# Hybrid decoder block on 8 cores: the first half of the key and value map goes first, on x without its root

## The edit

The first key and value chunk moves to the front of the order, the second behind convolution block 5. The first comes in three transfers, each with the parts of x (near and far) and the gain that go with its weight blocks; they land in slots 0 and 13. Both chunks multiply h_raw, which now has all 256 tokens. The mean squares by token come out of PSUM bank 5 after block 5, from two products with two columns each; their inverse roots, one number for each token (on partitions), are the scale of the copies of keys and values out of PSUM. The filler products are gone, the scaling of far x by GpSimd too, and the tables of taps and tap products are laid out anew. The load of x_own is issued ahead of the attn_out chunks, not ahead of the gate chunks.

```diff
-ORDER = ([("conv", c) for c in range(KC - 2)] + [("kv", n) for n in range(2)] + [("q", n) for n in range(4)]
+ORDER = ([("kv", 0)] + [("conv", c) for c in range(KC - 2)] + [("kv", 1)] + [("q", n) for n in range(4)]
...
-FILL = 5
...
-TAP_STEPS = {2: 8, 3: 8, 4: 8, 5: 6, 6: 4, 7: 5, 8: 4, 10: 1, 11: 4, 12: 1, 13: 6, 14: 6, 15: 6, 16: 6, 17: 6, 18: 6, 19: 5}
+TAP_STEPS = {3: 8, 4: 8, 5: 8, 6: 6, 7: 7, 8: 6, 10: 2, 11: 4, 12: 2, 13: 6, 14: 6, 15: 6, 16: 6, 17: 6, 18: 6, 19: 3}
...
-PROD_STEPS = {3: 11, 4: 11, 5: 11, 6: 16, 7: 13}
-SUM_STEPS = {6: 0, 7: 1}
+PROD_STEPS = {4: 11, 5: 11, 6: 11, 7: 16, 8: 13}
+SUM_STEPS = {7: 0, 9: 1}
...
+F_X = HN
+F_N1 = F_X + 2 * P
+N_BLOCK = F_N1 + KC
...
+        pieces = [w_raw[slot] for slot in (0, SLOTS - 1)]
+        piece = [t[:, 0:2 * N_BLOCK].rearrange("p (k n) -> p k n", k=2) for t in pieces]
+        kv_piece = [t[:, :, 0:F_X] for t in piece]
+        x_piece = [t[:, :, F_X:F_N1] for t in piece]
+        gain = pieces[0][:, F_N1:N_BLOCK]
+        rs_tok = stat[:, 12:16]
...
-            sp.dma_start(early[:, 0:E_SECOND], x_early[:, 0:E_SECOND]).then_inc(s_early, 16)
-            sp.dma_start(early[:, E_SECOND:], x_early[:, E_SECOND:]).then_inc(s_second, 16)
-            sp.dma_start(w_raw[0][:, CHUNK // 2:], wts[0][:, CHUNK // 2:]).then_inc(s_landed[0], 16)
-            for i in range(1, N_CHUNKS):
-                if i == 2:
+            sp.dma_start(pieces[0][:, 0:N_BLOCK], x_first[:, 0:N_BLOCK]).then_inc(s_early, 16)
+            sp.dma_start(pieces[0][:, N_BLOCK:2 * N_BLOCK], x_first[:, N_BLOCK:]).then_inc(s_next, 16)
+            sp.dma_start(pieces[1][:, 0:2 * N_BLOCK], x_second).then_inc(s_second, 16)
+            sp.dma_start(early[:, :], x_early).then_inc(s_third, 16)
+            sp.dma_start(w_raw[1][:, CHUNK // 2:], wts[1][:, CHUNK // 2:]).then_inc(s_landed[1], 16)
+            for i in range(2, N_CHUNKS):
+                if i == 4:
                     sp.dma_start(x_far[:, :, :], x_rest).then_inc(s_far, 16)
-                if i == AT["gate", 0]:
+                if i == SLOTS - 1:
+
+                    sp.wait_ge(s_used, 1)
+                    sp.wait_ge(s_raw, KC)
+                    sp.wait_ge(s_xsq, 3)
+                    sp.wait_ge(s_xsqf, 2)
+                if i == AT["attn_out", 0]:
                     sp.wait_ge(s_prods, 2)
                     sp.dma_start(x_own[:, :], x).then_inc(s_own, 16)
...
-            pool.wait_ge(s_gained, KC)
-            pool.wait_ge(s_xrs, 2)
-            rs = x_rs[:, 0:HALO].unsqueeze(1).broadcast_to([P, KC, HALO])
-            pool.tensor_tensor(h_t[:, :, 0:HALO], h_far[:, :, :], rs, ALU.mult).then_inc(s_hfar, 1)
...
+            def first_kv():
+
+
+                for k in range(KC // 2):
+                    if k < 3:
+                        pe.wait_ge((s_early, s_next, s_second)[k], 16)
+                    pe.wait_ge(s_raw, k + 1)
+                    for b, t in ((PREV, prev), (OWN, own)):
+                        mm = pe.matmul(ps[:, b, :], h_raw[:, k, t], kv_piece[k // 2][:, k % 2, :], start=k == 0, stop=False)
+                mm.then_inc(s_used, 1)
+
             def first_conv():
-                w = w_raw[0][:, :].rearrange("p (s k n) -> p s k n", s=2, k=KC)
-                pe.wait_ge(s_early, 16)
+                w = w_raw[1][:, :].rearrange("p (s k n) -> p s k n", s=2, k=KC)
+                pe.wait_ge(s_third, 16)
                 for k in range(KC):
-                    if k == KC // 2:
-
-                        constant_products(FILL)
-                        pe.wait_ge(s_second, 16)
                     pe.wait_ge(s_raw, k + 1)
-                    mm = pe.matmul(ps[:, 4, 0:CONV_IN], first_gate[k // 4][:, k % 4, :], h_raw[:, k, :], start=k == 0, stop=k == KC - 1)
+                    mm = pe.matmul(ps[:, 4, 0:CONV_IN], first_gate[:, k, :], h_raw[:, k, HALO:2 * P], start=k == 0, stop=k == KC - 1)
                 mm.then_inc(s_gt0, 1)
-                constant_products(FILL)
-                pe.wait_ge(*landed(0))
+                pe.wait_ge(s_landed[1], 16)
                 for k in range(KC):
-                    if k == 4:
+                    if k == 1:
                         pe.wait_ge(s_xss, 1)
-                        pe.matmul(ps[:, 0, HALO:2 * P], mean_w[:, :], x_ss[:, HALO:2 * P], start=True,
+                        pe.matmul(ps[:, 2, HALO:2 * P], mean_w[:, :], x_ss[:, HALO:2 * P], start=True,
                                   stop=True).then_inc(s_xms, 1)
-                    mm = pe.matmul(ps[:, 5, 0:CONV_IN], w[:, 1, k, :], h_raw[:, k, :], start=k == 0, stop=k == KC - 1)
+                    mm = pe.matmul(ps[:, 5, 0:CONV_IN], w[:, 1, k, :], h_raw[:, k, HALO:2 * P], start=k == 0, stop=k == KC - 1)
                 mm.then_inc(s_used, 1)
...
-                    if n == 2:
+                    if n == 5:
+
+                        pe.wait_ge(s_glu, 4)
                         pe.wait_ge(s_far_ss, 1)
-                        pe.matmul(ps[:, 1, 0:HALO], mean_w[:, :], x_ss[:, 0:HALO], start=True, stop=True).then_inc(s_xms, 1)
+                        for b, t in ((PREV, prev), (OWN, own)):
+                            mm = pe.matmul(ps[:, 5, 2 * b:2 * b + 2], x_ss[:, t], mean_w[:, 0:2], start=True, stop=True)
+                        mm.then_inc(s_xms, 1)
                     if n == KC - 2:
...
                 if kind == "kv":
                     if n == 0:
-
-                        pe.wait_ge(s_hfar, 1)
-                    whole_chunk(i, n, [(PREV, prev), (OWN, own)])
+                        first_kv()
+                    else:
+
+                        pe.wait_ge(s_gained, KC // 2)
+                        whole_chunk(i, n, [(PREV, prev), (OWN, own)], h_raw)
...
             for e in range(2):
-                act.wait_ge((s_early, s_second)[e], 16)
-                act.activation(x_sq[:, e * NEAR // 2:(e + 1) * NEAR // 2], x_near[e], ACT.Square).then_inc(s_xsq, 1)
+                if e == 0:
+                    act.wait_ge(s_early, 16)
+                act.wait_ge((s_next, s_second)[e], 16)
+                act.activation(x_sq[:, e * NEAR // 4:(e + 1) * NEAR // 4], x_piece[e][:, :, HALO:2 * P],
+                               ACT.Square).then_inc(s_xsq, 1)
+            act.wait_ge(s_third, 16)
+            act.activation(x_sq[:, NEAR // 2:NEAR], x_near, ACT.Square).then_inc(s_xsq, 1)
+            for e in range(2):
+                act.activation(x_sq_far[:, e * FAR // 4:(e + 1) * FAR // 4], x_piece[e][:, :, 0:HALO],
+                               ACT.Square).then_inc(s_xsqf, 1)
             act.wait_ge(s_xms, 1)
...
             def far_gained():
                 act.wait_ge(s_far, 16)
-                act.activation(x_sq_far[:, :], x_far[:, :, :], ACT.Square).then_inc(s_xsq, 1)
-                for k in range(KC):
-                    act.activation(h_far[:, k, :], x_far[:, k, :], ACT.Copy,
+                act.activation(x_sq_far[:, FAR // 2:FAR], x_far[:, :, :], ACT.Square).then_inc(s_xsqf, 1)
+                for k in range(KC // 2, KC):
+                    act.activation(h_raw[:, k, 0:HALO], x_far[:, k - KC // 2, :], ACT.Copy,
                                    scale=vec[:, V_N1 + k:V_N1 + k + 1]).then_inc(s_gained, 1)
-            def far_root():
+            def token_roots():
                 act.wait_ge(s_xms, 2)
-                act.activation(x_rs[:, 0:HALO], ps[:, 1, 0:HALO], ACT.Sqrt, bias=eps[:, :]).then_inc(s_xrt, 1)
+                act.activation(rs_tok, ps[:, 5, 0:4], ACT.Sqrt, bias=eps[:, :]).then_inc(s_xrt, 1)
...
             def store_kv():
                 act.wait_ge(*used("kv", 1))
+                act.wait_ge(s_xrs, 2)
                 for b in (PREV, OWN):
-                    act.activation(kv_tok[:, b, :], ps[:, b, :], ACT.Copy).then_inc(s_kv, 1)
+                    act.activation(kv_tok[:, b, :], ps[:, b, :], ACT.Copy, scale=rs_tok[:, 2 * b:2 * b + 1]).then_inc(s_kv, 1)
                 act.wait_ge(s_kv, 2)
...
-                if k % 4 == 0:
-                    dve.wait_ge((s_early, s_second)[k // 4], 16)
-                dve.tensor_scalar(h_raw[:, k, :], x_near[k // 4][:, k % 4, :], early[:, E_N1 + k:E_N1 + k + 1], None,
-                                  ALU.mult).then_inc(s_raw, 1)
-
-
-            dve.wait_ge(s_xsq, 2)
+                if k in (0, 1, 2, 4):
+                    dve.wait_ge((s_early, s_next, s_second, None, s_third)[k], 16)
+                if k < KC // 2:
+                    dve.tensor_scalar(h_raw[:, k, :], x_piece[k // 2][:, k % 2, :], gain[:, k:k + 1], None,
+                                      ALU.mult).then_inc(s_raw, 1)
+                else:
+                    dve.tensor_scalar(h_raw[:, k, HALO:2 * P], x_near[:, k - KC // 2, :], gain[:, k:k + 1], None,
+                                      ALU.mult).then_inc(s_raw, 1)
+
+
+            dve.wait_ge(s_xsq, 3)
             step(dve.tensor_tensor(x_sq[:, 0:NEAR // 2], x_sq[:, 0:NEAR // 2], x_sq[:, NEAR // 2:NEAR], ALU.add))
...
```

(92 more changed lines are left out.)

## What the kernel has to compute

```python
def _rmsnorm(x, g):
    xf = x.astype(jnp.float32)
    y = xf * lax.rsqrt(jnp.mean(xf * xf, axis=-1, keepdims=True) + EPS)
    return (y * g.astype(jnp.float32)).astype(x.dtype)
...
        h = _rmsnorm(x, norm1_g[l])
        proj = h @ w_in[l]
        q, k, v, conv_in, gate_logits = jnp.split(proj, splits, axis=-1)
        q = _partial_rope(_rmsnorm(q, q_norm_g[l]), positions)
        k = _partial_rope(_rmsnorm(k, k_norm_g[l]), positions)
        y_attn = _sliding_window_sink_attention(q, k, v, sinks[l]) @ w_attn_out[l]
        y_conv = _conformer_conv(conv_in, conv_w[l], conv_b[l], conv_norm_g[l],
                                 conv_norm_b[l], w_conv_out[l])
        gates = jax.nn.sigmoid(gate_logits + gate_b[l]).reshape(b, s, N_BRANCH, D_MODEL)
        merged = gates[:, :, 0] * y_attn + gates[:, :, 1] * y_conv
        x = x + merged @ w_out[l]
        hn = _rmsnorm(x, norm2_g[l])
        x = x + jnp.square(jax.nn.relu(hn @ w_up[l])) @ w_down[l]
```

## The kernel as it stood

| | before |
|---|---|
| time, median of 3 runs | 270.87 us (270.56 to 270.88) |
| time of the profiled execution | 270.2 us |
| its span on the slowest core | 268.6 us |
| TensorE busy | 262.6 us (98%) |
| VectorE busy | 165.3 us (62%) |
| ScalarE busy | 88.0 us (33%) |
| GpSimd busy | 7.5 us (3%) |
| moved by DMA | 72.89 MB, 271 GB/s over the span |

### Its profile

How to read it: one execution, slowest core, us unless ns; L and a number is a source line. 1 busy time by engine, 2 the same in 40 slices (tenths; PEclk the granted TensorE clock), 3 DMA queues, 4 the chain that set the end, 5 groups by cost and what they waited for, 6 DMA issues and landing times.

```text
span 268.6 us, 4690 instructions; the slowest of 8 cores (267.3 to 268.6 us)
## 1 busy us (share of the span) xinstructions
PE 262.6 (98%) x1898; PEld 171.4 (64%) x1898; DVE 165.3 (62%) x427; ACT 88.0 (33%) x212; POOL 7.5 (3%) x22
## 2 busy tenths in 40 slices
PE   6899999999999999999999999999999999999995
PEld 6899984445965555444444459999999953333343
DVE  0568797789999998549122020332428598888563
ACT  2235967943578884246100023100000000000040
POOL 2003022000000000000000000000000000000000
PEclk9999999999999999999999999999999999999999
DMA  6999999927999999999999999999989989000002
GB/s 153 369 328 353 331 303 331 293 83 227 317 329 355 332 349 342 348 343 350 345 349 343 311 334 326 340 356 356 326 294 317 307 304 314 17 0 1 0 2 78
DMA packets 10677, 72.89 MB, mean 271 GB/s; under 512 B 1184, under 2 KB 1440, under 8 KB 2208
## 3 DMA queue, kind: packets, MB, share of 16 engines
q1 hardware_dynamic: 10368, 71.35, 79.0%
q10 hardware_dynamic: 288, 1.25, 1.4%
HBM read 72.07 MB, written 0.52 MB: 270 GB/s over the span
## 4 chain that ended last, share of the span: by engine, by line
PE 92%; DMA 2%; DVE 2%; ACT 1%; POOL 1%; issue 0%; ACTq 0%
PE ps L386 36%; PE ps L540 21%; PE ps L577 16%; PE ps L438 8%; PE ps L556 3%; DMA early<-x_early 2%; PE ps L475 2%; PE ps L504 2%; PE ps L413 1%; PE ps L489 1%; PE ps L398 1%; POOL x_sq_far L360 1%; DVE h_t L1002 1%; DVE x_rs L992 0%; PE ps L422 0%; PE ps L524 0%
## 5 line engine op out<-in xcount | busy, mean ns | idle before, releaser
L386 PE MATMUL ps<-w_raw,h_t 128*128 128x512 f32 x128 | 57.1, 598 | 0.0
L540 PE MATMUL ps<-hn_tr,w_raw 128*64 128x128 f32 x1024 | 56.6, 273 | 0.0
L540 PEld LDWEIGHTS ps<-hn_tr,w_raw 128*64 128x64 f32 x1024 | 55.8, 137 | 1.0 <-issue 0.9
L1048 DVE SCALAR_TENSOR_TENSOR y<-glu,early,y 128x128 f32<-128x128 f32 x180 | 51.3, 358 | 0.4 <-ACT y L740 0.4
L386 PEld LDWEIGHTS ps<-w_raw,h_t 128*128 128x128 f32 x128 | 23.6, 190 | 28.8 <-issue 28.5
L577 PE MATMUL ps<-w_raw,a_tr 128*64 128x512 f32 x56 | 27.6, 592 | 0.0
L438 PE MATMUL ps<-h_t,w_raw 128*128 128x158 f32 x192 | 26.4, 298 | 0.0
L577 PE MATMUL ps<-t_buf,forms 128*64 128x512 f32 x56 | 26.3, 592 | 0.0
L438 PEld LDWEIGHTS ps<-h_t,w_raw 128*128 128x128 f32 x192 | 26.0, 190 | 0.5 <-issue 0.5
L1199 DVE TENSOR_TENSOR a_pos<-a_pos,rs_b 128x512 f32<-128x512 f32 x8 | 5.5, 692 | 27.4 <-ACT a_pos L871 27.4
L577 PE MATMUL ps<-w_raw,forms 128*64 128x512 f32 x56 | 21.5, 592 | 0.0
(11 more groups left out here) (168 smaller groups left out, 281.3 us busy)
## 6 DMA issues: line engine op xcount, KB each, us to landing
w_raw<-wts SPq DMA_DIRECT2D x65, 1024.0 KB, 15.4
row<-rows ACTq DMA_DIRECT2D x1, 1096.0 KB, 13.3
early<-x_early SPq DMA_DIRECT2D x1, 733.5 KB, 8.4
early<-x_early SPq DMA_DIRECT2D x1, 576.0 KB, 6.3
w_raw<-wts SPq DMA_DIRECT2D x1, 512.0 KB, 9.2
x_own<-x SPq DMA_DIRECT2D x1, 512.0 KB, 4.7
x_far<-x_rest SPq DMA_DIRECT2D x1, 392.0 KB, 11.6
out<-x SPq DMA_DIRECT2D x1, 256.0 KB, 2.2
```

What stands on the lines that cost most here:

```text
L386: mm = pe.matmul(ps[:, b, :], lhs[:, k, t], w[:, k4, :], start=k == 0, stop=k == KC - 1)
L540: mm = pe.matmul(ps[e * HD:(e + 1) * HD, g % 4, b * P:(b + 1) * P], w[:, k4, c0:c0 + HD], hn_tr[:, k, :], start=k == 0 and b == 0, stop=k ...
L1048: dve.scalar_tensor_tensor(out=y[:, c, :], in0=glu[:, c, j:j + P], scalar=vec[:, V_TAP + c * TAPS + j:V_TAP + c * TAPS + j + 1], in1=y[:, ...
```

## Timing with the edit

The edit saved 0.9% of the run time.

| | before | after |
|---|---|---|
| time, median | 270.76 us (270.56 to 270.88, 4 runs) | 268.25 us (268.05 to 268.64, 4 runs) |
| ratio after / before | | 0.991, 95% interval 0.9893 to 0.9927 |
| span of the slowest core, profiled | 268.6 us | 266.2 us |
| block 1 starts on TensorE, earliest to latest core | 14.57 to 15.85 us | 17.99 to 19.31 us |
| first channel mean on TensorE (behind gate chunk 6), earliest to latest core | 111.42 to 112.80 us | 108.44 to 109.86 us |

What follows compares the result with a forecast made beforehand. TensorE, busy 98% of the span, was taken to bound the kernel. Moving 6.9 us of products for a 4.3 us later first block gains 2.6 us, plus a 0.4 us wait removed: 268.0 us, range 266.8 to 269.6.

Steps and rivals of the forecast that it cites:

- The start of the first product: At the kernel's start: first piece of 388 KB lands at about 6.4 us and TensorE starts at 6.9 us.
- The half pace: First key and value products on TensorE: half pace expected to about 10.3 us, costing 1.7 us.
- Block 1's start: End of the first convolution block on TensorE, put at about 20.2 us against 15.9 before.
- landings stay ahead of their use: Weight stream: data were to land before TensorE needs them; no wait was counted.
- waiting only before its first product and for the far squares: TensorE before the change: busy 98% of the span, its trace showing only these waits, the latter brief.
- VectorE keeping pace: VectorE gets blocks 4.3 us later, must finish 3 us sooner; idle of 2.9 and 1.3 us should cover it.
- Start lost is end lost: Whole kernel: time is won only if the same products end earlier on TensorE; start gain of 2.6 us counted in full.
- the wait for the far squares: TensorE's wait of 0.4 us goes; the token mean squares cost about what the removed one did.

## Review

### Why the prediction was right, and which of its steps were not

The forecast was 268.0 us and 268.25 us was measured. The mechanism held. Several terms were mis-sized by 0.7 to 1 us each, some for the change and some against it, and they nearly cancelled: that the sum came within 0.3 us is in part luck.

**The main cause.** The kernel is bound by TensorE, and at its start TensorE has more time than data: before, the chunk of convolution block 1 landed only at 13.2 to 15.5 us, and up to then there were the 4.6 us of products of block 0 to do. On the slowest core it had landed at 13.4 us and started only at 15.9 us, as block 0's own pieces landed late there (7.0 and 9.6 us) and fillers stood between its products. The change puts 6.9 us of key and value products, whose first operands are small and land early, into this stretch, and takes them out behind convolution block 5. It pays with the extra bytes ahead of block 1, which starts at 19.3 us on the latest core and no longer at 15.9 us. That is 6.9 less 3.5 us, and the removal of a wait of 0.4 us comes on top. What shows it: with the same loads and the same scaling, but the products issued behind block 5, the kernel took 277.06 us, where the kernel before took 270.28 us on the same chip, and its eight cores were 6.3 us slower in the mean than those of the changed kernel. Leaving out the filler products is not the cause by itself: the kernel before without them took 270.52 us, against 270.28 for the one with them, ratio 1.0004 (0.999 to 1.0017), as some of its cores then ran block 0 at half pace. It counts only together with the move. With fillers put back into the changed kernel it took 269.11 us, so about 1 us of the gain hangs on the fillers being gone, which the moved products make possible.

**The start of the first product** was put at 6.9 us and came at 5.3 to 5.9 us, straight behind the warm-up products. The first piece landed at 4.3 us on the slowest core; my estimate of 6.4 us took bytes away from the 7.0 us of the old first transfer at the stream's pace, and the slowest core of before had been served late. On its other cores that transfer had landed at 4.7 to 6.7 us, and on four of them the first products had begun at 5.5 to 5.9 us. One core's landing isn't the kernel's.

**The half pace** was put at 3.4 us of products, a cost of 1.7 us. From the start of the 16 instructions to the next product it was 7.6 us in place of 6.9: 0.7 us lost. On the slowest core of before, the warm-up had ended at half pace and a gap of 1.45 us followed; there the full pace came only after 10 us. With the earlier landing there is no gap, and from about 7.4 us on each instruction starts 0.43 us after the last. I had read the rise as a moment, 10.3 us, and it depends on what TensorE did before. The term was 1.0 us too large, against the change.

**Block 1's start** was put at 20.2 us by these two terms and came at 18.0 to 19.3 us. The key and value half was over at 13.4 us and not at 15.5, which left 1 us of the 2.1 us at block 1 (19.2 us on the slowest core), so the start won 3.6 us from slowest core to slowest core and not 2.6. The step that landings stay ahead of their use was wrong, though: on the four latest cores TensorE waited 0.5 to 0.7 us for block 1's chunk. The memory stream, not the pace of TensorE, is what sets the start of block 1 there. The forecast had also read the kernel before as waiting only before its first product and for the far squares. That holds for its slowest core; on four others TensorE had waited 0.4 to 1.6 us for the same chunk.

**VectorE keeping pace** was the step put at nothing, and it missed by 0.8 us. TensorE came to gate chunk 0 3.9 us earlier than before, but VectorE had its masks only 2.9 us earlier (76.45 against 79.33 us for the last step of the first ones). Before the change the other engines were ahead by little. On the slowest core the first masks were done 0.9 us before the scores that follow them, and ScalarE's first scaled probabilities only 0.3 us before TensorE turned them: they were ready at 84.66 us (82.96 and 1.70), and TensorE took them at 84.97.

```profile
82.96 1.70 ACT L817 ACTIVATE probs<-probs,total 128x256 f32<-128x256 f32 x4 [0.69 <-DVE total L1124]
```

I counted VectorE's idle time and not this margin. After the change the turned probabilities waited 0.4 us on all eight cores, and the scores ahead of them ran late too. With 2.1 us of tap steps moved from the query stages to a stage where VectorE idles, the wait was gone on all eight cores, the way from block 1 to the first channel mean was 0.8 us shorter in the mean, and the kernel took 267.37 us in one execution. The row of the wait names ScalarE, but ScalarE had waited for VectorE.

**Start lost is end lost** was assumed throughout and held: with 2.2 us of filler products put back into the changed kernel, block 1 came 1.58 us later in the mean of the cores and the first channel mean 1.50 us later, and the time was 269.11 us.

**The end** was not in the forecast. TensorE's last products are 3.07 us earlier than before, the span only 2.4 us shorter. The rest is in the last store: from the first channel mean to the end of the span it is 156.0 to 156.5 us on the eight cores, against 155.8 to 156.0 before, and the last 128 KB from the SyncE queue landed in 2.6 us on the slowest core where they had taken 1.7. It is no accident of one execution: in the profiled executions of the kernel before, with and without its fillers, this store took 1.7 to 1.9 us on the 16 cores, and in those of the changed kernel and its three variants 1.8 to 2.9 us on the 32 cores. Why is open; the store is the same in all of them, and nothing was run on it.

So the sum was 2.6 + 0.4 = 3.0 us forecast. Measured on the spans of the slowest cores it is 3.6 for the start, 0.3 for the wait for the far squares (0.4 less what the token mean squares cost more), less 0.8 for the wait behind VectorE and 0.7 at the end: 2.4 us.

### What to carry to other kernels

At the start of a kernel that streams its weights, order the maps by products per byte: what has much work for few bytes goes first, even if its scale is not known yet and must be applied behind the product. Here 1 MB of key and value weights holds 6.9 us of products, and 1 MB of convolution weights 4.3 us. Where fillers only keep the clock up, look for real products that can stand in their place. When a stage is pulled forward on the bounding engine, compare for each hand-over after it when the other engine is ready and when it is asked, not how much it idles: at the tightest one a margin of 0.3 us was all there was here. And with several cores, read the start on each of them, as the time is that of the latest core.

### What the runs showed of the hardware

**The two cores of a pair are not served alike at the start.** Cores 4 and 5 of the changed kernel, us 10 to 15 (columns: PE, PEld, DVE, ACT, POOL busy, granted clock, DMA share, GB/s):

```profile
10.00:15.00 5.00, 4.85 (x19) 2.59 (x18) 1.47 (x5) 1.24 (x3) 0.00 (x0) 1.00 0.94 218
```

```profile
10.00:15.00 5.00, 5.00 (x21) 3.08 (x22) 1.83 (x6) 1.24 (x3) 0.00 (x0) 1.00 0.98 386
```

Core 4 moved 218 GB/s and core 5 386, and core 5 ended 1.6 us earlier (264.6 against 266.2 us). In this run each pair (0 and 1, 2 and 3, 4 and 5, 6 and 7) had one core that started block 1 by 18.3 us and one that started at 18.9 us or later. "HBM Reference" in the Trainium skill, Specifications, says that the two cores of a domain share its bandwidth, some 358 GB/s each when both stream; the mean of the two here, 302 GB/s, is below that, and in us 62 to 72 the slowest core reached 348 GB/s, but at the start the halves were not even.

**The pace is told by the products, not by the granted clock, in the first microseconds.** The profile gives a granted clock of 1.00 from the start of the kernel, while the 20 warm-up instructions took 4.64 us, twice their later pace (10 in 1.1 to 1.3 us). In the kernel before without its fillers, core 3 ran block 0 at half pace up to 15 us with 1.00 in the column. After a fall inside the kernel the column does show it: 0.61 in us 11 to 14 on core 0 of the same run.

**A gap can cost twice.** With the key and value products issued behind block 5, a wait of 2.33 us for the chunk of block 1 was followed by 1.5 us lost at the lower clock (6.10 us for 32 instructions in place of 4.56, granted clock 0.72 in us 18 to 24). Waits of 0.4 to 1.6 us for the same chunk, on four cores of the kernel before, cost nothing more: the 32 instructions took 4.6 us.
